# Mixture-of-experts stage in two lanes by expert parity, with each expert's weights loaded once

### Which function is being tuned?

```python
N_GROUPS, EXPERTS_PER_GROUP, TOP_K, D_EXPERT = 4, 8, 2, 512   # 32 experts
...
    order = jnp.argsort(flat_e)                # 1280 pairs of token and expert, by expert
...
    def expert_block(args):
        xi, e = args                            # rows of one expert
        return (jax.nn.silu(xi @ wg[e]) * (xi @ wu[e])) @ wd[e]   # 1024x512, 1024x512, 512x1024

    yb = lax.map(expert_block, (xb, blk_e)).reshape(P, D)
    out = jnp.zeros((NT + 1, D), f32).at[buf_tok].add(yb.astype(f32) * buf_w[:, None])
...
    x = x + g2 * hier_moe(h, lp)
```

### What does the change do?

- Experts are dealt to two lanes by parity: expert 2i + u is the i-th of lane u, and each lane walks its own blocks with its own weight buffers and PSUM banks. Every expert gets at least one block. TensorE alternates between the lanes.
- The loads from the second block of a lane on carry a condition (`cond`): they move data only where the expert differs from that of the lane's block before.
- SyncE waits for the gate product ahead of the gate load and for the up product ahead of the up load; TensorE waits for the gate weights ahead of the gate product and for the up weights ahead of the up product. The products stay 256 columns wide.
- The first weights of each lane are issued during the last tiles of the tail, before the routing is known, since expert 0 and expert 1 always come first. The first rows of the lanes are transposed ahead of the loop, and those of the next block between up product and the transpose of the current one.
- A weight matrix is laid out so that each partition reads one contiguous run (16 KB for gate and up, two of 8 KB for down), and the transposes read the gathered rows with a stride to match.
- ScalarE instead of VectorE copies the transposed rows. The final norm's gain is loaded in the tail, and the router's small tiles move to another buffer.

```diff
-NB = NE + (2 * TOK - NE) // BT
-NB += NB % 2
-SLOTS = NB * BT
+LANES = 2
+LE = NE // LANES
+NBL = LE + (2 * TOK - LE) // BT + 1
+NB = LANES * NBL
...
+    t[:, T_THR] = -1
+    t[:, T_EXP:T_EXP + NE] = [LANES * (i % LE) + i // LE for i in range(NE)]
...
-        e_w = [(ring[:, 0], ring[:, 1], hTf[:, 0:4096].rearrange("p (k n) -> p k n", n=D)),
-               tuple(flat(fm[:, :, :])[:, 4096 * i:4096 * (i + 1)].rearrange("p (k n) -> p k n", n=(COLS, COLS, D)[i]) for i in range(3))]
+        fmf, modf = flat(fm[:, :, :]), modk[:, :, :, :].rearrange("p c b n -> p (c b n)")
+        e_home = [(fmf[:, 5120:9216], fmf[:, 9216:13312], hTf[:, 0:4096]), (ringf[:, 0:4096], ringf[:, 4096:8192], fmf[:, 0:4096])]
+        e_w = [tuple(h.rearrange("p (k n) -> p k n", n=n) for h, n in zip(homes, (FE, FE, D))) for homes in e_home]
...
+        e_x = [vf_[0:BT, D * u:D * (u + 1)].rearrange("s (q k) -> s k q", k=KD) for u in range(2)]
+        e_rows = [vf_[0:BT, D * u:D * (u + 1)] for u in range(2)]
...
-            for it0, it1 in ((0, 1), (1, NT)):
-                with sp.Fori(it0, it1) as t:
-                    sp.wait_ge(*s_tail.dve.at("h2", t))
-                    sp.dma_start(h2d[bass.ds(t * P, P), :], h2).then_inc(h2_out, 16)
+            w_dram = [A[n].rearrange("l e (p k) n -> p (l e) (k n)", p=P) for n in ("expert_gate", "expert_up")]
+            down_dram = A["expert_down"].rearrange("l e (h q c) n -> q (l e) h (c n)", h=2, c=2)
+            down_home = [e_home[u][2].rearrange("p (h n) -> p h n", h=2) for u in range(LANES)]
+
+            def keep_rows(t):
+                sp.wait_ge(*s_tail.dve.at("h2", t))
+                sp.dma_start(h2d[P * t:P * (t + 1), :], h2).then_inc(h2_out, 16)
+
+            for t in range(NT - 2):
+                keep_rows(t)
+            sp.wait_ge(*s_mix.dve.at("o", NT - 1))
+            for i in range(2):
+                sp.dma_start(e_home[0][i], w_dram[i][:, 0, :]).then_inc((ga_in, up_in)[i][0], 16)
+            sp.dma_start(down_home[0], down_dram[:, 0]).then_inc(dn_in[0], 16)
+            keep_rows(NT - 2)
+            sp.wait_ge(*s_tail.pe.at("mix1", NT - 1))
+            for i in range(2):
+                sp.dma_start(e_home[1][i], w_dram[i][:, 1, :]).then_inc((ga_in, up_in)[i][1], 16)
+            sp.dma_start(bias_row[:, :], A["final_norm_g"].partition_broadcast(P)).then_inc(fin_in, 16)
+            keep_rows(NT - 1)
+            sp.wait_ge(*s_tail.pe.at("logits", NT - 1))
+            sp.wait_ge(h2_out, 16 * NT)
+            sp.dma_start(down_home[1], down_dram[:, 1]).then_inc(dn_in[1], 16)
 
             sp.wait_ge(*s_route.dve.at("eb"))
-            n_blocks = sp.value_load(eb_i[0:1, NB:NB + 1], min_val=0, max_val=NB)
-            eg = A["expert_gate"].rearrange("l e (k p) n -> p (l e k) n", p=P)
-            eu = A["expert_up"].rearrange("l e (k p) n -> p (l e k) n", p=P)
-            ed = A["expert_down"].rearrange("l e (k p) n -> p (l e k) n", p=P)
-            sp.sem_inc(*s_moe.sp.open())
-            with sp.Fori(0, NB // 2) as j:
-                for u in range(2):
-                    with sp.If(j * 2 + u < n_blocks):
-                        e = sp.value_load(eb_i[0:1, bass.ds(j * 2 + u, 1)], min_val=0, max_val=NE - 1)
-                        sp.wait_ge(*s_moe.pe.at(f"up{u}", j, 1))
-                        if u == 1:
-                            sp.wait_ge(rows_in[0], j * 16 + 16)
-                        sp.dma_start(e_w[u][0], eg[:, bass.ds(e * KD, KD), :]).then_inc(gu_in[u], 16)
-                        sp.dma_start(e_w[u][1], eu[:, bass.ds(e * KD, KD), :]).then_inc(gu_in[u], 16)
-                        sp.wait_ge(*s_moe.pe.at(f"down{u}", j, 1))
-                        sp.dma_start(e_w[u][2], ed[:, bass.ds(e * 4, 4), :]).then_inc(dn_in[u], 16)
+            n_blocks = [sp.value_load(eb_i[0:1, 2 * NB + u:2 * NB + u + 1], min_val=0, max_val=NBL - 1) for u in range(LANES)]
+            with sp.Fori(1, NBL - 1) as j:
+                for u in range(LANES):
+                    M = s_moe[u]
+                    with sp.If(j < n_blocks[u]):
+                        e = sp.value_load(eb_i[0:1, bass.ds(j + u * NBL, 1)], min_val=0, max_val=LE - 1)
+                        other = sp.value_load(eb_i[0:1, bass.ds(j + (NB + u * NBL), 1)], min_val=0, max_val=1)
+                        for i in range(2):
+                            sp.wait_ge(*M.pe.at(("gate", "up")[i], j, 1))
+                            sp.dma_start(e_home[u][i], w_dram[i][:, bass.ds(e * LANES + u, 1), :].rearrange("p e n -> p (e n)"), cond=other).then_inc((ga_in, up_in)[i][u], 16)
+                        sp.wait_ge(*M.pe.at("down", j, 1))
+                        sp.dma_start(down_home[u], down_dram[:, bass.ds(e * LANES + u, 1)].rearrange("p e h n -> p (e h) n"), cond=other).then_inc(dn_in[u], 16)
                     sp.end_ifs()
 
-            sp.wait_ge(*s_route.dve.at("eb"))
-            sp.dma_start(bias_row[:, :], A["final_norm_g"].partition_broadcast(P)).then_inc(fin_in, 16)
...
-            n_blocks = pe.value_load(eb_i[0:1, NB:NB + 1], min_val=0, max_val=NB)
-            S = s_moe.pe
-            pe.sem_inc(*S.open())
-            with pe.Fori(0, NB // 2) as j:
-                S.begin(j)
-                for u in range(2):
-                    with pe.If(j * 2 + u < n_blocks):
+            n_blocks = [pe.value_load(eb_i[0:1, 2 * NB + u:2 * NB + u + 1], min_val=0, max_val=NBL - 1) for u in range(LANES)]
+
+            def rows_pe(u, sem, step):
+                pe.sem_inc(waited, 1)
+                for k in range(KD):
+                    m = nc.tensor.transpose(ps[u][:, BT * k:BT * (k + 1)], e_x[u][:, k, :], ident[0:BT, 0:BT])
+                m.then_inc(sem, step)
+
+            for u in range(LANES):
+                pe.sem_inc(*s_moe[u].pe.open())
+                pe.wait_ge(rows_in[u], 16)
+                rows_pe(u, *s_first.pe.tick(f"xT{u}"))
+            for u in range(LANES):
+                pe.wait_ge(*s_first.act.at(f"xT{u}"))
+            with pe.Fori(0, NBL - 1) as j:
+                for u in range(LANES):
+                    M, S = s_moe[u], s_moe[u].pe
+                    S.begin(j)
+                    with pe.If(j < n_blocks[u]):
                         wg, wu, wd = e_w[u]
-                        pe.wait_ge(rows_in[u], j * 16 + 16)
-                        pe.wait_ge(*s_moe.dve.at(f"xT{u}", j, 1))
-                        pe.sem_inc(waited, 1)
-                        for k in range(KD):
-                            m = nc.tensor.transpose(ps[u][:, BT * k:BT * (k + 1)], e_x[u][:, P * k:P * (k + 1)], ident[0:BT, 0:BT])
-                        m.then_inc(*S.tick(f"xT{u}"))
-                        pe.wait_ge(*s_moe.dve.at(f"xT{u}", j))
-                        pe.wait_ge(gu_in[u], j * 32 + 32)
-
-                        pe.wait_ge(*s_moe.dve.at(f"h{1 - u}", j, 1 - u))
-
-                        for w_, bank in ((wg, 2), (wu, 3)):
+                        pe.wait_ge(*M.act.at("xT", j, 1))
+                        pe.wait_ge(*M.dve.at("h", j, 1))
+                        for i, w_ in enumerate((wg, wu)):
+                            pe.wait_ge((ga_in, up_in)[i][u], j * 16 + 16)
                             for k in range(KD):
                                 for h in range(2):
-                                    m = nc.tensor.matmul(ps[bank][BT * h:BT * (h + 1), 0:256], e_xT[u][:, k, :], w_[:, k, 256 * h:256 * (h + 1)], start=k == 0, stop=k == KD - 1)
-                            m.then_inc(*S.tick(f"{'gate' if bank == 2 else 'up'}{u}"))
-                        pe.wait_ge(*s_moe.dve.at(f"h{u}", j))
+                                    m = nc.tensor.matmul(ps[2 + 2 * i + u][BT * h:BT * (h + 1), 0:256], e_xT[u][:, k, :], w_[:, k, 256 * h:256 * (h + 1)], start=k == 0, stop=k == KD - 1)
+                            m.then_inc(*S.tick(("gate", "up")[i]))
+                        pe.wait_ge(rows_in[u], j * 16 + 32)
+                        rows_pe(u, *S.tick("xT"))
+                        pe.wait_ge(*M.dve.at("h", j))
+                        pe.wait_ge(*M.dve.at("hT", j, 1))
+                        pe.sem_inc(waited, 1)
                         for c in range(2):
-                            m = nc.tensor.transpose(ps[4][:, P * c:P * (c + 1)], e_h[u][:, P * c:P * (c + 1)], ident)
-                        m.then_inc(*S.tick(f"hT{u}"))
-                        pe.wait_ge(*s_moe.dve.at(f"hT{u}", j))
+                            m = nc.tensor.transpose(ps[2 + u][:, 256 + P * c:256 + P * (c + 1)], e_h[u].rearrange("s (q c) -> s c q", c=2)[:, c, :], ident)
+                        m.then_inc(*S.tick("hT"))
+                        pe.wait_ge(*M.dve.at("hT", j))
                         pe.wait_ge(dn_in[u], j * 16 + 16)
-                        pe.wait_ge(*s_moe.dve.at(f"y{1 - u}", j, 1 - u))
+                        pe.wait_ge(*M.dve.at("y", j, 1))
                         for n in range(4):
                             for h in range(2):
```

(153 more changed lines are left out.)

24 lines of the change are left out of this document (11 added, 13 removed).

### What did one profiled run look like?

One profiled execution on the slowest core, in us unless ns is written; L12 is line 12 of the kernel. 1 busy time (PEld: TensorE's weight loads), 2 busy tenths in 40 slices (PEclk: granted clock), 3 DMA queues, 4 the chain that ended last, 5 costly groups with the idle time before them and its releaser, 6 DMA issues.

```text
span 1995.4 us, 35076 instructions
## 1 busy us (share of the span) xinstructions
PE 1537.7 (77%) x13948; PEld 1022.2 (51%) x13948; DVE 699.6 (35%) x1645; ACT 557.7 (28%) x1350; POOL 222.9 (11%) x385
## 2 busy tenths in 40 slices
PE   4989999789995888899865766177777777777770
PEld 2655674478774777777753334144334444344440
DVE  2000240145554676677754653111111111111115
ACT  3000125645554555556531211001010111001112
POOL 1000000111113232233200000210000000000002
PEclk9999999889997999999986786588898888888885
DMA  9433119000000000000012000599999999999994
GB/s 357 132 140 127 64 44 316 11 2 23 2 2 6 2 3 2 11 3 2 20 63 97 11 11 21 127 342 383 382 387 380 384 384 386 387 384 383 385 368 163
DMA packets 168469, 333.98 MB, mean 167 GB/s; under 512 B 24538, under 2 KB 41178, under 8 KB 168221
## 3 DMA queue, kind: packets, MB, share of 16 engines
q1 hardware_dynamic: 154368, 307.66, 42.7%
q0 software_dynamic: 4720, 14.95, 2.3%
q10 hardware_dynamic: 9264, 9.72, 1.5%
HBM read 302.93 MB, written 29.38 MB: 167 GB/s over the span
## 4 chain that ended last, share of the span: by engine, by line
PE 23%; DMA 15%; SPq 14%; DVE 9%; issue 2%; ACT 2%; POOL 1%; DVEq 0%; POOLq 0%; ACTq 0%
SPq L438 7%; DMA fm<-in_expert_up 7%; PE ps L1049 5%; DMA ring<-in_expert_up 5%; SPq L440 5%; PE ps L998 4%; PE ps L589 2%; PE ps L598 2%; SPq L437 2%; PE ps L804 2%; PE ps L842 1%; DMA x<-in_x_sample 1%; DVE ring L1762 1%; PE ps L852 1%; PE ps L1007 1%
## 5 line engine op out<-in xcount | busy, mean ns | idle before, releaser
L1049 PE MATMUL ps<-ring,vz 128*64 128x256 f32 x1216 | 167.5, 444 | 55.0 <-DMA ring<-in_expert_up 54.0
L513 PE MATMUL ps<-hT,ring 128*128 128x320 f32 x704 | 196.8, 439 | 8.5 <-ACT hT L1249 5.5
L1049 PE MATMUL ps<-fm,vz 128*64 128x256 f32 x1152 | 156.4, 439 | 50.7 <-DMA fm<-in_expert_up 49.6
L513 PEld LDWEIGHTS ps<-hT,ring 128*128 128x128 f32 x704 | 135.0, 193 | 75.1 <-issue 17.6
L1609 ACT ACT_TABLE_LOAD x37 | 47.5, 1283 | 435.4 <-issue 251.6
L1336 ACT COPY ring<-ps 64x256 f32<-64x256 f32 x300 | 110.1, 367 | 193.5 <-PE ps L589 189.8
L1049 PEld LDWEIGHTS ps<-ring,vz 128*64 128x64 f32 x1216 | 101.9, 161 | 114.6 <-issue 75.6
L2171 DVE TENSOR_TENSOR vz<-vz,ps 128x256 f32<-128x256 f32 x37 | 15.6, 421 | 396.6 <-PE ps L1049 396.6
L1049 PEld LDWEIGHTS ps<-fm,vz 128*64 128x64 f32 x1152 | 95.9, 159 | 105.5 <-issue 69.4
L1762 DVE COPY_PREDICATED ring<-tab,ps 128x256 f32<-128x256 int32 x150 | 66.8, 446 | 174.1 <-PE ps L598 174.1
L589 PE MATMUL ps<-ring 128*64 128x64 f32 x2400 | 105.6, 233 | 15.6 <-DVE ring L1762 6.0
(11 more groups left out here) (363 smaller groups left out, 2385.4 us busy)
## 6 DMA issues: line engine op xcount, KB each, us to landing
ring<-in_expert_gate SPq DMA_DIRECT2D x19, 2048.0 KB, 19.8
ring<-in_expert_up SPq DMA_DIRECT2D x19, 2048.0 KB, 24.0
hT<-in_expert_down SPq DMA_DIRECT2D x19, 2048.0 KB, 21.6
fm<-in_expert_gate SPq DMA_DIRECT2D x18, 2048.0 KB, 20.0
fm<-in_expert_up SPq DMA_DIRECT2D x18, 2048.0 KB, 23.9
fm<-in_expert_down SPq DMA_DIRECT2D x18, 2048.0 KB, 21.6
x<-in_ada_w SPq DMA_DIRECT2D x8, 2048.0 KB, 11.1
ring<-in_w_in SPq DMA_DIRECT2D x7, 2048.0 KB, 9.1
```

The costliest lines, as they stand in the source:

```text
L513: m = nc.tensor.matmul(ps[2 * (job % 2) + g][:, 0:HALF], ring[:, u, k, P * ct:P * (ct + 1)], hT[:, k, HALF * g:HALF * (g + 1)], start=k == ...
L1049: m = nc.tensor.matmul(ps[bank][BT * h:BT * (h + 1), 0:256], e_xT[u][:, k, :], w_[:, k, 256 * h:256 * (h + 1)], start=k == 0, stop=k == KD ...
```

### How long did it take before?

| | |
|---|---|
| timed runs, median of 3 (lowest to highest) | 1992.26 us (1988.97 to 1992.58) |
| profiled execution, its span | 1995.4 us |
| TensorE matmul busy | 1537.7 us (77%) |
| VectorE, ScalarE, GpSimd busy | 699.6, 557.7, 222.9 us |
| bytes moved by DMA | 333.98 MB |
| loads of a whole gate, up or down matrix | 19 + 18 of each, 2048 KB each |

### Did it help?

The kernel now needs 4.4% less time.

The changed kernel takes 1904.44 us (median; 1901.85 to 1907.05), the kernel before 1990.78 us beside it: 86 us less, a ratio of 0.956 (95% interval 0.954 to 0.958). Forecast were 1888 us, in a range of 1858 to 1920.

What follows compares the result with a forecast made beforehand. The prediction took saturated DMA engines to bound the expert loop: 1992 - 98 (fewer loads) - 10 (scatter and reload) + 8 (waits at reused blocks) gives 1892 us, put at 1888 for a likelier faster rate, between 1858 and 1920.

Steps and rivals of the forecast that it cites:

- the loop is bound by DMA: Expert loop: the DMA engines are saturated at 384 to 387 GB/s, and an output copy comes every 17.65 us.
- six loads fewer are worth 98 us net: Expert loop: weights of 30 blocks instead of 36 flow after the first product; 106 us, less about 8 for rows and outputs.
- the early loads free the scatter of token numbers and its reload, for 10 us: Before the loop: scatter and reload took 11.68 and 11.13 us with weights in the same queues; empty queues save 10 us.
- longer runs count nothing: Weight loads: larger contiguous runs may raise the DMA rate slightly; counted as nothing in the sum.
- reused blocks make loads wait for only 8 us: Expert loop: loads wait where reused blocks cluster, and empty experts add blocks; 8 us allowed as given back.
- 520 us of TensorE and 530 us of loads: Expert loop: all 37 blocks need about 520 us on TensorE, nearly the 530 us of the 30 loads.
- not 14: TensorE in the loop: a block's products, with transposes and copies, take about 14 us, also where weights are reused.
- the later start of the loads is in the count: Start of the loop: later loads start after the first gate product; said to be in the count, with no separate size.

### Why was the prediction right, and where its sum was off?

The kernel became 86 us faster (1990.78 to 1904.44 us), and the main cause is the number of bytes that the DMA engines move in the expert loop. They set its pace before (650 us at 378 GB/s, 246 MB), and the change leaves 208 MB: of 37 blocks of rows 32 still load weights, two of them ahead of the loop. With every block made to load its weights again, and all else as changed, the kernel took 1952.87 us, and the changed kernel 1907.9 us, each beside a kernel before of 1995.84 us: the skipped loads alone are 45 us.

- **That the loop is bound by DMA, and six loads fewer are worth 98 us net.** Right. 38 MB less at 378 GB/s are 101 us.
- **That the early loads free the scatter of token numbers and its reload, for 10 us.** Right in kind: 22.8 us became 8.7, so 14 us. The prediction had the weights in the same queues; they were in another queue and shared only the DMA engines. With both lanes' first weights issued after the routing instead, 12 MB lay in the way and not the 6 MB of the kernel before: the pair took 38.2 us and the kernel 1940.03 us, 32 more, while the loop itself stayed as long (561 and 560 us). The loads are worth issuing early because of what they would otherwise delay, less for their own time.
- **That longer runs count nothing.** Mis-sized. With the old 2 KB runs the kernel took 1926.28 us, 18 us more; the saturated rate was 383 instead of 398 GB/s.
- **That reused blocks make loads wait for only 8 us.** This is the step that failed, and it is the main reason why 1904 was measured and not 1888. The DMA engines ran dry for 14 us near 1430 us and for 10 us near 1820 us, 24 us together. By the kernel that always loads, reuse gave back still more: at its 402 GB/s the five skipped blocks are 78 us of loads, and skipping them brought 45. I compared totals, 520 us of TensorE and 530 us of loads, and took nearly equal totals for nearly full overlap. TensorE was even faster than I took it to be (12.7 us a block without waits, not 14). But each lane holds the weights of one block only, and when three of four blocks in a row reuse weights, no load can be issued until TensorE has worked them off. With every block loading, the DMA share was 1.01 and 1.02 in the same stretches.
- **That the later start of the loads is in the count.** It is not. The first load inside the loop is issued after the first gate product, 7 us into the loop; the kernel before had issued its first one before that product began, and the sum has no term for the difference.
- **What the sum left out.** ScalarE reaches its last stage later, since it walks through the empty iterations of a loop made longer; that stage took 46.8 us from the last output copy to the end, instead of 43.3.
- **What the sum was blind to.** That gate and up are waited for one by one was given no price. With one wait for both, the kernel took 1938.82 us, 31 us more (23 of them in the loop), and where all blocks load, 14 us more (17 in the loop). The steady rate was the same (401 and 398 GB/s); the waits pay most at both ends of the loop, and where the queue has run dry and is to be filled again.

By the two traces, whose spans differ by 90.2 us: 3.6 before the scatter, which is within the spread of single traces; 14.1 in scatter and reload, of which 2.1 are given back by the first rows of two lanes; 78.1 from the first gate product to the last output copy; less the 3.5 at the end. Of the 78.1, bytes are 101 and the rate about 12 (208 MB at 384 GB/s before and at 392 after, the rates of the long windows without a dry stretch), less 24 for dry stretches and 7 before the first load; 4 us stay unassigned. So a part of the good fit is luck: the dry stretches cost 16 us more than allowed and the start 7, and against them stood 12 us of rate and 4 us of scatter that the sum didn't have.

Along one path the prices add up. The kernel with early loads, long runs and lanes, but with every block loading and one wait for gate and up, took 1966.61 us, 29 us less than the kernel before; the separate waits brought 14 us more, and the skipped loads 45, which together are the 88 us from 1995.84 to 1907.9. Taken back one at a time from the changed kernel, the edits cost 45 (skips), 32 (early loads), 18 (runs) and 31 us (waits), which is more than the gain: the late loads then put twice as much in the way of the scatter as the kernel before did, and one wait for both costs more where loads are skipped. That the work is split into two lanes, and that ScalarE copies the transposed rows, was not measured by itself.

### What carries over to other kernels?

Where a loop is bound by loads, count the bytes, but then lay the loads and the compute of each block beside each other in order: equal totals don't overlap if the work without loads comes in clusters and the buffers hold one block ahead. Give each load its own wait on both sides, since a drained queue is refilled from there: one wait for two loads cost 31 us here, and 14 us where no load was skipped. And look at the small transfers that share the DMA engines with a big one: here 8.7 us of scatter and reload became 38.2 behind 12 MB.

### What did the runs show of the hardware?

- A small transfer pays for what is in the queues: the scatter of token numbers and its reload took 8.7 us with no weights in flight, 22.8 with 6 MB and 38.2 with 12 MB of them issued from another queue. The Trainium skill, "DMA: Bandwidth & Descriptors", section "Queues, rings and completion order", says that a DMA engine takes turns between its queues packet by packet; these times grow with the bytes in flight, and don't show how the turns are dealt.
- The saturated DMA engines moved 383 GB/s in runs of 2 KB and 398 to 402 GB/s in runs of 16 and 8 KB. The Trainium skill, same page, section "Specifications", has 435 GB/s for the fabric's ceiling and about 358 GB/s as a core's limit from HBM, which is a stack's 716 GB/s divided by two cores. The kernel in which every block loads moved 402 GB/s over 374 us: under the first, over the second. This kernel runs on one core, and for it the measurement decides.
- A load in short runs holds the queue that issues it. While the DMA engines were saturated, an up load in runs of 2 KB took SyncE 8.85 us to issue and one in a run of 16 KB 0.33 us; the first up load of the kernel before, with only its gate load ahead of it, took 0.53 us.
- TensorE's granted clock was 1.00 (2.4 GHz) while blocks came without long waits, and a block then took 12.7 us. After waits of some us the same 64 gate and up products took longer, as two blocks in a row of the kernel with one wait for gate and up show:

```profile
1650.91 9.28 PE L1074 MATMUL ps<-ring,vz 128*64 128x256 f32 x64 [5.71 <-DMA ring<-in_expert_up]
...
1666.03 7.13 PE L1074 MATMUL ps<-fm,vz 128*64 128x256 f32 x64
```

The first took 9.28 us after a wait of 5.71 us, at a granted clock of 0.76 on the mean (a mix of the two levels); the second took 7.13 us without a wait, at 1.00. So TensorE was fastest just where it was the limit, which made the reused blocks cheaper than their mean cost of before had told.
